# Retention weights loaded in the last DeltaNet head, decays made among the first sums, feed-forward rows loaded among second-layer weights

**Trace summary.** The page is one execution under the profiler, slowest core; times in us unless marked ns, Lnnn a source line. Parts: engine busy times, 40 slices in busy tenths (PEclk is TensorE's granted clock), DMA queues, the critical chain, the costliest instruction groups (busy, mean ns, idle before and its releaser), DMA issues.

```text
span 2061.0 us, 44314 instructions; the slowest of 8 cores (2038.6 to 2061.0 us)
## 1 busy us (share of the span) xinstructions
PE 1717.6 (83%) x14174; PEld 1067.9 (52%) x14174; DVE 1013.8 (49%) x2653; ACT 882.5 (43%) x2265; POOL 586.2 (28%) x796
## 2 busy tenths in 40 slices
PE   6449888888888888888888488598678899999998
PEld 2335456555655556555566277486533344444443
DVE  0531456665667565665556446747745323222212
ACT  2734354555555554454434524614634224233211
POOL 0012233143322422222212256656612102112020
PEclk9559999999999899988999599899889999999999
DMA  9640100100010000001232131112179949789391
GB/s 272 216 73 6 11 2 7 12 7 2 7 12 2 7 2 2 7 21 64 88 111 71 16 51 22 21 51 73 22 143 202 195 113 114 125 126 133 75 136 41
DMA packets 157164, 137.21 MB, mean 67 GB/s; under 512 B 22800, under 2 KB 140304, under 8 KB 156944
## 3 DMA queue, kind: packets, MB, share of 16 engines
q0 software_dynamic: 119296, 55.68, 22.9%
q1 hardware_dynamic: 37648, 78.70, 11.7%
HBM read 181.65 MB, written 8.39 MB: 92 GB/s over the span
## 4 chain that ended last, share of the span: by engine, by line
PE 66%; DVE 9%; issue 8%; DMA 7%; ACT 5%; POOL 1%; DVEq 1%; SPq 1%; ACTq 0%; POOLq 0%
PE bank L78 64%; DMA wst<-w_fi 4%; PE bank L81 2%; DMA xt<-xs 2%; DVE yT L109 1%; DMA yT<-ada_w 1%; DVE Sf L103 1%; DVE rts L93 1%; ACT L84 1%; DVE Sb L103 1%; ACT Xs L87 1%; ACT yT L87 1%; DVE rst L106 1%; DMA rwk<-w_in 1%; POOL qtok L93 1%
## 5 line engine op out<-in xcount | busy, mean ns | idle before, releaser
L109 DVE CAST_PREDICATED yT<-lm,bank 128x256 bf16<-128x256 uint8 (+1 forms) x728 | 271.7, 408 | 191.3 <-PE bank L78 131.5
L87 ACT CAST Xs<-bank 128x256 bf16<-128x256 f32 x624 | 211.3, 383 | 59.2 <-PE bank L78 57.6
L78 PE MATMUL bank<-yT,wst 128*128 128x512 bf16 x928 | 209.2, 385 | 12.5 <-DMA wst<-w_fi 12.5
L93 POOL TENSOR_TENSOR Ks<-ktg,neG 128x256 bf16<-128x256 bf16 x104 | 63.7, 612 | 489.5 <-DVE ktg L90 427.5
L78 PE MATMUL bank<-hT,wqk 128*128 128x512 bf16 (+2 forms) x736 | 195.2, 381 | 1.5 <-ACT Lrow L87 1.5
L93 DVE TENSOR_TENSOR aT<-bank,sg 128x512 bf16<-128x512 f32 x88 | 60.8, 691 | 230.8 <-PE bank L78 196.5
L78 PE MATMUL bank<-yT,Mn 128*128 128x128 bf16 x1248 | 153.2, 229 | 22.2 <-DVE yT L109 9.1
L87 ACT CAST yT<-bank 128x256 bf16<-128x256 f32 (+2 forms) x188 | 86.3, 459 | 186.6 <-PE bank L78 185.7
L78 PE MATMUL bank<-yT,Xs 128*128 128x64 bf16 x1248 | 134.9, 198 | 29.4 <-ACT Xs L87 27.3
L78 PEld LDWEIGHTS bank<-yT,wst 128*128 128x128 bf16 x928 | 91.1, 99 | 124.8 <-issue 21.1
L84 ACT ACTIVATE sg<-bank 128x512 bf16<-128x512 f32 x88 | 52.5, 597 | 232.5 <-PE bank L78 232.3
(11 more groups left out here) (253 smaller groups left out, 3577.2 us busy)
## 6 DMA issues: line engine op xcount, KB each, us to landing
wst<-w_fi POOLq DMA_DIRECT2D x58, 512.0 KB, 9.5
xt<-xs SPq DMA_DIRECT2D x34, 512.0 KB, 6.3
hT<-w_fi POOLq DMA_DIRECT2D x60, 256.0 KB, 7.7
ob<-w_fo SPq DMA_DIRECT2D x22, 512.0 KB, 8.3
kT<-ada_w SPq DMA_DIRECT2D x8, 1024.0 KB, 5.3
vtok<-ada_w SPq DMA_DIRECT2D x8, 1024.0 KB, 5.4
out<-ob SPq DMA_DIRECT2D x16, 512.0 KB, 2.7
x<-xo SPq DMA_DIRECT2D x12, 512.0 KB, 5.6
```

What stands on the lines that cost most here:

```text
L78: return self.real.matmul(out, lhsT, rhs, start=start, stop=stop) if self.real else Nothing()
L87: return self.real.copy(out, in_) if self.real else Nothing()
L93: return self.real.tensor_tensor(out, a, b, op) if self.real else Nothing()
L109: return self.real.copy_predicated(out, mask, data) if self.real else Nothing()
```

**Timings so far.**

- measured, median of 3: 2054.46 us
- the profiled execution: 2062.55 us, span 2061.0 us (slowest core, core 3)
- spans of the 8 cores: 2038.6 to 2061.0 us
- TensorE: busy 1717.6 us, 83%
- VectorE: busy 1013.8 us, 49%
- ScalarE: busy 882.5 us, 43%
- GpSimd: busy 586.2 us, 28%
- chain that ended last: TensorE 66%, VectorE 9%, issue 8%, DMA 7%

**Reference program.**

```python
def hybrid_mixer(h_ctx, h_lat, w_in, ...):          # T = 256 + 4096, width 1024, 4 + 4 heads of 128
    p = concat([h_ctx, h_lat]) @ w_in
    qkv_a, z, ab, rq, rk, rv, rg = split(p)
    # (A) gated DeltaNet: short conv on q/k/v, two directions -> norm * silu(z)
    # (B) retention, two directions:
    rq = apply_rope(rq, cos, sin); rk = apply_rope(rk, cos, sin) * HEAD_DIM ** -0.5
    lg = log_sigmoid(ret_decay_logit)
    r_f = retention_chunkwise(rq, rk, rv, lg[0])
    r_b = to_bwd(retention_chunkwise(to_bwd(rq), to_bwd(rk), to_bwd(rv), lg[1]))
    o_ret = head_group_norm(r_f + r_b, ret_norm_g) * silu(rg)
    return concat([o_gdn, o_ret])

def retention_chunkwise(q, k, v, log_gamma):         # per chunk
    decay = where(diff >= 0, exp(lg * diff), 0)
    inner = ((q k^T) * decay) v
    o = inner + (q * exp(lg * (pos + 1))) R;  R = exp(lg * C) * R + (k * exp(lg * (C - 1 - pos)))^T v

x = x + g1 * (y @ w_out)
x = x + g2 * (silu(gate) * up) @ w_ffn_out           # gate, up = h2 @ w_ffn_in, D_FF = 2816
return rms_norm(x, final_g)
```

**Modification.** Three things are moved. (1) The first pair's rwk is issued by GpSimd at slot 46 of the last DeltaNet head, after that head's z projections. The tile gets the place in SBUF where the DeltaNet projection weights wqk lay (rwk and rwq change places, and a padding tile aligns them). (2) Before the first pair ScalarE makes only the small tables (kds, kfs, gC). The 16 exponentials of the 128 x 128 tables are made in units 2 to 5 of the first sums, in memory of vown that is not yet in use, and VectorE joins them before unit 7. The rope tables are issued in the order in which the units use them, and VectorE waits for the first two pieces at unit 0 and for the rest at unit 3. (3) The four x1[1] rows of the second group, formerly issued in a row behind the first two second-layer slices, are issued behind slices 2, 5, 9 and 13, and fgrow behind the last slice.

```diff
+        dpad = SB(esD, "dpad", [128, 62], BF16)
         wqk = [SB(esD, "wqk%d" % i, [128, 8, 128], BF16) for i in range(4)]
...
-        rwk = SB(esE, "rwk", [128, 8, 512], BF16); rwq = SB(esE, "rwq", [128, 8, 512], BF16)
+        rwq = SB(esE, "rwq", [128, 8, 512], BF16); rwk = SB(esE, "rwk", [128, 8, 512], BF16)
...
+        dr = vown[:].rearrange("p c h x -> p (c h x)")[:, 0:2048].bitcast(F32).rearrange("p (d h x) -> p d h x", d=2, h=4)
...  sp_program
-            for bb in range(4):
-                sp.dma_start(x1[1][bb], rows(xo, 4 + bb)).then_inc(*d_x1[4 + bb].dma(4 + bb))
-            sp.dma_start(fgrow[:], rowc[:, RO_FG:RO_FG + DM]).then_inc(*d_row.dma("fg"))
             for j in range(2, 22):
                 sp.wait_ge(*wfo_ok.at(j - 2))
                 sp.dma_start(ob[j % 2], wfov[:, j, :]).then_inc(*d_ob[j % 2].dma(("wfo", j)))
+                if j in (2, 5, 9, 13):
+                    bb = (j - 1) // 4
+                    sp.dma_start(x1[1][bb], rows(xo, 4 + bb)).then_inc(*d_x1[4 + bb].dma(4 + bb))
+            sp.dma_start(fgrow[:], rowc[:, RO_FG:RO_FG + DM]).then_inc(*d_row.dma("fg"))
...  act_program, before the first pair
-            act.wait_ge(*d_pos.at("pos"))
-            dr = rts[1][:].rearrange("p a j h x -> p (a j h x)").rearrange("p (d h x) -> p d h x", d=2, h=4)
...
             for hh in range(4):
                 for d in range(2):
-                    lg = lgc[:, d * 4 + hh:d * 4 + hh + 1]
-                    act.activation(gC[:, d * 4 + hh:d * 4 + hh + 1], csmf[:, 4:5], AF.Exp, scale=lg)
-                    act.activation(dr[:, d, hh, :], DIST[d], AF.Exp, scale=lg)
-                    act.activation(arow[:, d, hh, :], rpos[:, d, :], AF.Exp, scale=lg)
-                act.activation(gC[:, 8 + hh:9 + hh], csmf[:, 5:6], AF.Exp, scale=lgc[:, 4 + hh:5 + hh]).then_inc(*rc_act.up(("dr", hh)))
+                    act.activation(gC[:, d * 4 + hh:d * 4 + hh + 1], csmf[:, 4:5], AF.Exp, scale=lgc[:, d * 4 + hh:d * 4 + hh + 1])
+                act.activation(gC[:, 8 + hh:9 + hh], csmf[:, 5:6], AF.Exp, scale=lgc[:, 4 + hh:5 + hh]).then_inc(*rc_act.up(("gC", hh)))
...
+        def act_decay(act, hh):
+            act.wait_ge(*d_pos.at("pos"))
+            for d in range(2):
+                lg = lgc[:, d * 4 + hh:d * 4 + hh + 1]
+                act.activation(dr[:, d, hh, :], DIST[d], AF.Exp, scale=lg)
+                m = act.activation(arow[:, d, hh, :], rpos[:, d, :], AF.Exp, scale=lg)
+            m.then_inc(*rc_act.up(("dr", hh)))
...  act_sums
+                        elif c0 == OWN0:
+                            act.wait_ge(*rc_dve.at("ds"))
...
+                if p == 0 and 2 <= u < 6:
+                    act_decay(act, u - 2)
...  dve_program's part before the first pair becomes dve_decay
+        def dve_decay(dve):
+            dve.wait_ge(*rc_act.at("dr", 3))
+            for d in range(2):
+                m = dve.scalar_tensor_tensor(dr[:, d, :, :], dr[:, d, :, :], QS, MI[d].unsqueeze(1).to_broadcast([128, 4, 128]), ALU.mult, ALU.mult)
+            m.then_inc(*rc_dve.up("dm"))
+            dve.wait_ge(*rc_dve.at("dm"))
+            dve.tensor_tensor(Dsum[:], dr[:, 0, :, :], dr[:, 1, :, :], ALU.add).then_inc(*rc_dve.up("ds"))
+            af = arow[:].rearrange("p d h x -> p (d h x)")
+            dve.tensor_scalar(af, af, QS, None, ALU.mult).then_inc(*rc_dve.up("arow"))
+            dve.wait_ge(*rc_dve.at("arow"))
...  dve_sums
-            dve.wait_ge(*d_cs.at("all"))
             for u in range(NS + 2):
+                if p == 0 and u in (0, 3):
+                    dve.wait_ge(*d_cs[u // 3].at("all"))
+                if p == 0 and u == 7:
+                    dve_decay(dve)
...
                 if kind == "ctx":
+                    if p == 0:
+                        dve.wait_ge(*rc_act.at("gC", 3))
...  pool_program
-            pool.dma_start(rwk[:, :, 0:256], wv[:, :, 2576:2832]).then_inc(*d_rwk.dma())
-            pool.dma_start(rwk[:, :, 256:512], wv[:, :, 3088:3344]).then_inc(*d_rwk.dma(0))
-            for c0, G in kgroups:
-                pool.dma_start(cs_sb[:, c0:c0 + G, :], cs[:, c0:c0 + G, :]).then_inc(*d_cs.dma("all"))
+            for i, (c0, G) in enumerate([(0, 2)] + [(c0, 4) for c0 in range(OWN1, NCH, 4)] + [(c0, 4) for c0 in range(OWN0, OWN1, 4)]):
+                pool.dma_start(cs_sb[:, c0:c0 + G, :], cs[:, c0:c0 + G, :]).then_inc(*d_cs[i // 2 > 0].dma("all"))
...  pool_between
+            if h == 3 and s == 46:
+                pool.wait_ge(*zp.at(3, 3))
+                pool.dma_start(rwk[:, :, 0:256], wv[:, :, 2576:2832]).then_inc(*d_rwk.dma())
+                pool.dma_start(rwk[:, :, 256:512], wv[:, :, 3088:3344]).then_inc(*d_rwk.dma(0))
```

More of the change, by code:

```diff
@@ L318, in build @@
         wstage = [far[4 + i].bitcast(F32) for i in range(4)]
-        x1 = [[far[6 + bb].bitcast(F32) for bb in range(2)] + [SB(esM, "x10%d" % bb, [128, DM], F32)[:] for bb in range(2)]]
+        x1 = [[far[6 + bb].bitcast(F32) for bb in range(2)]]
         fsq = SB(esM, "fsq", [128, DM], BF16); fxn = [SB(esM, "fxn%d" % i, [128, DM], BF16) for i in range(2)]
@@ L323, in build @@
         fpad = SB(esM, "fpad", [128, 480], BF16)
+        x1[0] += [SB(esM, "x10%d" % bb, [128, DM], F32)[:] for bb in range(2)]
         wst = [[far[4 + q].rearrange("p (k h x) -> p k h x", k=4, h=2) for q in range(2)]]
@@ L349, in build @@
         d_adr = [sig("d_adr%d" % i) for i in range(2)]; d_brow = [sig("d_brow%d" % i) for i in range(2)]; adp = sig("adp"); mr_ok = sig("mr_ok"); mdp = sig("mdp")
-        d_cs = sig("d_cs"); d_pos = sig("d_pos"); d_rwk = sig("d_rwk"); d_rwq = sig("d_rwq"); rc_act = sig("rc_act"); rc_dve = sig("rc_dve")
+        d_cs = [sig("d_cs%d" % i) for i in range(2)]; d_pos = sig("d_pos"); d_rwk = sig("d_rwk"); d_rwq = sig("d_rwq"); rc_act = sig("rc_act"); rc_dve = sig("rc_dve")
         r_k = sig("r_k"); r_v = sig("r_v"); r_rot = sig("r_rot"); r_kt = sig("r_kt"); r_kd = sig("r_kd"); r_vt = sig("r_vt"); r_kv = sig("r_kv")
@@ L1568, in dve_program @@
             dve.tensor_scalar(lgc[:], lgc[:], -1.0, None, ALU.mult).then_inc(*rc_dve.up("lg"))
[L1569 to L1578, removed]
             for p in range(2):
```

**Forecast.** The prediction took the wait for rwk to bound the DeltaNet-retention boundary and the DMA engines the feed-forward stage: -14.3 + 1.0 - 3 = -16.3 us, so 2038 us, between 2031 and 2044.

**After the run.** The kernel now needs 0.52% less time.

The changed kernel takes 2045.94 us (median of 5 runs), the kernel before on the same chip 2056.33 us. The ratio is 0.9948, 95% interval 0.9930 to 0.9966, that is 7 to 14 us less, about 10.7 us. The forecast was 2038 us, between 2031 and 2044, and the measured time lies above that range: the direction is right and the forecast gain too large by half.

What follows compares the result with a forecast made beforehand.

Steps and rivals of the forecast that it cites:

- the feed-forward part of the change: Feed-forward stage: DMA engines are the limit, TensorE waits 11.6 us for weights; spreading rows and sending fgrow last brings 3 us.
- The boundary: Between DeltaNet and retention: with rwk loaded in the last head, TensorE starts near 1177.1, removing 14.3 us, all on the path.
- The rope tables: Start of retention: first pieces at 1182, rest before 1190; TensorE can do two units without them, about 8 us.
- The rival: Tables landing at 1197.00 hold TensorE at its third unit; early start gives 1 to 2 us; 2057 us, chance slower 0.01.
- Decays and issues: Exponentials and VectorE's decay work among the first sums cost 0.5 us, two GpSimd issues inside the last DeltaNet head 0.5 us.
- rows and weights alike at 200 GB/s: Feed-forward stage: three of four rows still move before the last wait at 200 GB/s, waits mostly shift; fgrow alone 2.6 us.

**Why the prediction missed.**

**The main cause.** The gain comes from the boundary between DeltaNet and retention, about 13 us, and the feed-forward part of the change, forecast to bring 3 us more, costs time. With the boundary part alone (weights early, decays and tables moved, rows and last constant where they were) the kernel is 14 us faster (ratio 0.9932), with the feed-forward part alone it is 6 us slower (1.0029, interval 1.0002 to 1.0057), with both it is 10.7 us faster (0.9948).

**The boundary was forecast right.** The forecast took away 14.3 us of idle TensorE, the wait for the first pair's k and v weights, and gave back 1 us. Over the 8 cores the time from DeltaNet's last output scaling to the first retention matmul fell from 15.5 to 2.4 us, 13.1 us less, against the 13.3 us forecast. The cores were not alike: in the trace before, TensorE waited 15.4 to 18.5 us on five of them and 10.5 to 10.7 us on three, and those three have the shortest spans (2038.6 to 2043.0 us). The time is that of the slowest core, so the 15.55 us read on that one was the right figure for it: there the same stretch fell from 16.9 to 2.3 us.

**The rope tables came in time.** The forecast had the first pieces some 5 us after GpSimd could begin to issue and TensorE busy with two units for about 8 us. The first rope started 3.8 us after GpSimd began to issue them, and TensorE ran through 588 matmuls, 63.51 us, without a wait. The rival, that tables as late as before would hold TensorE at its third unit, did not come about. A wait at that place was a real danger: with the weights alone loaded early and the decays left in front, TensorE waited 8.24 us at just that unit, for VectorE and its decays.

**Decays and issues cost nothing that shows.** The forecast gave them 1 us. DeltaNet, from its first projection matmul to its last output scaling, took 1023.1 us before and 1021.9 us after on the mean of the cores, the first sums 68.2 us in both, and retention as a whole 340.2 and 341.0 us.

**The step that failed is the one on the feed-forward part, a term of -3 us that came out as a cost.** It said that the DMA engines are the limit there and that the four rows and the last constant, issued ahead of everything, delay the first-layer weights, so that spreading the rows and sending the constant late brings 3 us. But GpSimd has three weight slots full at the start and issues the next load only when TensorE frees the first, 9.6 us into the part. Until then the second group's rows met only second-layer slices: with them in front the DMA share in the second 5 us was 0.99 to 1.00, with the rows spread 0.06 to 0.21. They did slow the first reload of weights, which landed 8.6 to 15.4 us after its issue with the rows in front and 5.3 to 13.1 us with the rows spread, but on the two cores read with the rows in front TensorE then waited only 1.1 and 0.2 us for it. The change sent three of the four rows when the share was already above 1. There they met the first-layer weights: waits of up to 7.2 us followed in the changed kernel, and weights that landed up to 28.6 us after their issue with the feed-forward part alone. Left out of that place the rows gave 6.2 us back (483.5 to 477.3 us of feed-forward stretch, first to last gate product); left out of the old place they gave 0.3 us (476.9 to 476.6 us, on two chips, so good to about 2 us). The forecast priced rows and weights alike at 200 GB/s, the average of a 50 us slice. In windows of 5 us the trace before shows the engines full in the second 5 us as well (share 0.99), but at 297 GB/s and with rows and slices, not with first-layer weights. The forecast needed which transfers are in flight when, and had only how busy the engines are.

The Trainium skill, page "DMA: Bandwidth & Descriptors", section "Queues, rings and completion order", says that each DMA engine takes turns between the queues that it has work for, packet by packet. The trace agrees as far as it shows this: with the feed-forward part alone a row issued on SyncE's queue at 1560.77 us landed after 9.6 us, while weights issued on GpSimd's queue at 1563.46 us took 21.2 and 28.6 us, so neither queue waited for the other to end.

**A wait can cost more than its length.** After a wait of 7.36 us for weights 16 matmuls took 5.70 us instead of 3.62 us, at a granted clock of 0.63. The length of the wait alone does not set that price: after a wait of 3.01 us with the boundary part alone 16 such matmuls took 5.30 us, after one of 2.96 us in the kernel before 3.61 us. On the mean of the cores the waits for first-layer weights sum to 13.3 us with the feed-forward part alone and to 8.0 us with the boundary part alone, a difference of 5.3 us, and the stretch is 6.4 us longer.

**What does not close.** The forecast was 16.3 us, the terms measured are 13.1 us at the boundary less 1.2 us in the feed-forward stretch and 0.8 us in retention, 11.1 us by the first two traces, near the 10.7 us timed. On the whole span the mean of the cores fell by 14.1 us; the other 3.0 us lie ahead of DeltaNet's end, where only the two weight issues and the places of some tiles differ; they are taken for scatter between executions, which was not tested. The size of the feed-forward part's cost stays loose. By the first two traces it is 1.2 us, by the timed ratios 3 us (both parts against the boundary part alone) and 6 us (alone, 0.4 to 12), by traces on one chip 6.4 us. The low figure rests on the kernel before, whose stretch was 480.1 us in its only trace. The two kernels with early weights and the rows in front took 476.9 and 476.6 us on another chip. They also differ from it in where some feed-forward tiles lie in SBUF (two input rows of the first group are moved, as in the full change) and in when the cores arrive. Which of these makes the 3 us was not tried. Nor was it tried how much of the cost is the late constant (0.5 MB) and how much the rows; leaving out the rows alone brought the stretch back to within 1 us of the kernel with rows and constant in front.

**What to carry to other kernels.**

Where the transfers of a stretch are its limit, look for the time before its first refill: with weight slots full, the refill waits for the first slot to come free, and what is sent in that time can be nearly free (here 0.3 us for 2 MB), while the same bytes sent later cost 6.2 us. Read such a stretch in windows as short as one step, not as the page's slices, and list which transfers are in flight in each: a full DMA share alone does not tell whether the engines carry what the next step waits for. When a load at a stage boundary is moved ahead, list what the engine asks for next and when: the early weights alone left an 8.24 us wait for the decay work, and the decays had to move with them.

**What the runs showed of the hardware.**

The decay work is longer where it now stands, among the first sums. Timeline of VectorE and GpSimd after the change, core 2:

```profile
1202.43 1.82 DVE L103 SCALAR_TENSOR_TENSOR vown<-vown,cstf 128x512 f32<-128x512 f32 x2
1202.72 2.11 POOL L93 TENSOR_TENSOR kn<-rts 128x256 bf16<-128x256 f32 x2 [1.07 <-DVE rts L93]
1204.35 1.03 DVE L93 TENSOR_TENSOR Dsum<-vown 128x512 f32<-128x512 f32 x1
1205.31 1.52 DVE L99 TENSOR_SCALAR arow<-arow 128x1024 f32<-128x1024 f32 x1
```

With GpSimd idle beside it, ahead of the sums, the same VectorE work took 1.29, 0.69 and 0.69 us, and the pair of GpSimd operations takes 1.41 us when VectorE does not run such work. Here they take 1.82, 1.03, 1.52 and 2.11 us. It costs nothing, since TensorE went on without a wait. The Trainium skill, page "SBUF — State Buffer", section "Who interferes with whom", says that a VectorE instruction with two SBUF inputs contends with a GpSimd instruction that reads SBUF, and that tensor_scalar can enter a two-port mode in which whichever of the two engines issues first blocks the other. These durations agree with contention; which engine held the ports is not seen.

A rate that was not expected: with the four rows in front one core moved 348 GB/s for 5 us (rows of 4 KB per partition), where the stretch limited by first-layer weights stays at some 200 GB/s with the DMA share above 1.1. The page of the kernel before shows the same over the whole span (queue, packets, MB, share of the 16 engines' time; q0 carries GpSimd's transfers, most of them weights cast on the way, q1 SyncE's):

```profile
q0 software_dynamic: 119296, 55.68, 22.9%
q1 hardware_dynamic: 37648, 78.70, 11.7%
```

GpSimd's queue took 0.41% of the engines' time for each MB landed, SyncE's 0.15%. The large plain rows are cheap for the engines, the cast weights are not. MB and GB/s count bytes as they land, so a float32 weight cast to bf16 counts for half of what is read.
